# Cross attention: query roots begun on ScalarE, and tile 0's first output block ahead of tile 1's values

## What was changed

The root of the query norms is begun by ScalarE, as exp(-0.5 ln(ss/128 + eps)), and VectorE does one Newton step on it. Tile 0's root stands ahead of ScalarE's copy of the turned queries, tile 1's behind it. VectorE takes both maxima before it divides tile 0's weights; the low part of the first output block is split behind tile 0's copy and tile 1's division. The transposes signal each half of the memory tokens by itself. Tile 1's values are multiplied behind tile 0's first output block, and the two copies of tile 1's weights stand behind tile 0's high and low parts.

```
+        def act_query_root(act, i):
+            c = rs_cols(f"xq{i}")
+            act.drain()
+            act.activation(tmp[:, c], ss[:, c], ACT.Ln, scale=1.0 / P, bias=eps)
+            act.drain()
+            act.activation(rstd[:, c], tmp[:, c], ACT.Exp, scale=-0.5).then_inc(sem("query_rs0"), 1)
+
+        def dve_query_newton(v, l, i):
+            c = rs_cols(f"xq{i}")
+            v.wait_ge(sem("query_rs0"), 2 * l + i + 1)
+            v.tensor_scalar(var[:, c], ss[:, c], 1.0 / P, EPS, ALU.mult, ALU.add)
+            v.drain()
+            dve_newton(v, c)
+
+        def dve_newton(v, c):
             v.tensor_tensor(tmp[:, c], rstd[:, c], rstd[:, c], ALU.mult)
             v.drain()
             v.scalar_tensor_tensor(tmp[:, c], tmp[:, c], -0.5, var[:, c], ALU.mult, ALU.mult)
             v.drain()
             v.scalar_tensor_tensor(rstd[:, c], tmp[:, c], 1.5, rstd[:, c], ALU.add, ALU.mult)
             v.drain()
...
 (pe_cross_probs_T)
             for m in range(2):
                 for h in range(4):
                     ins = pe.transpose(psXT[i][:, m, h, :], xP[:, 4 * i + h, m * P:(m + 1) * P], ident)
-            ins.then_inc(sem("x_probs_T"), 1)
+                ins.then_inc(sem(f"x_probs_T{m}"), 1)
...
 (pe_cross)
             pe_cross_probs_T(pe, l, 0)
-            pe.wait_ge(sem("x_pT_dve"), 2 * l + 1)
-            pe.wait_ge(sem("x_pT_act"), 2 * l + 1)
-            pe_cross_out(pe, l, 0, (0, 1, 2, 3)).then_inc(sem("xo_T"), 1)
+            pe_cross_out(pe, l, 0)
             pe_cross_probs_T(pe, l, 1)
-            pe.wait_ge(sem("x_pT_dve"), 2 * l + 2)
-            pe.wait_ge(sem("x_pT_act"), 2 * l + 2)
-            pe_cross_out(pe, l, 1, (0, 1, 2, 3)).then_inc(sem("xo_T"), 1)
...
 (pe_xo)
                         .then_inc(sem("mm_done" if i else "tile0_done"), 1)
+                    if i == 0 and b == 0:
+                        pe_cross_out(pe, l, 1)
...
 (act_cross)
-                ins.then_inc(sem("xq_squares"), 1)
+                if i == 0:
+                    act_query_root(act, 0)
                 act.wait_ge(sem("x_queries_T"), 2 * l + i + 1)
                 c = slice(i * P, (i + 1) * P)
                 act.activation(headsT[:, 0:4, c], ps[:, i, :].rearrange("p (h s) -> p h s", h=4), ACT.Copy) \
                     .then_inc(sem("x_qT"), 1)
                 if i == 0:
                     act_split_to(act, cnt, s + 3)
+                else:
+                    act_query_root(act, 1)
...
-            act.wait_ge(sem("x_probs_T"), 2 * l + 1)
+            act.wait_ge(sem("x_probs_T0"), 2 * l + 1)
             act.activation(xPT[:, 0, :, 0:P], psXT[0][:, 0, :, :], ACT.Copy).then_inc(sem("x_pT_act"), 1)
             act.activation(warm, ident[:, 0:1], ACT.Silu)
             act_split_to(act, cnt, s + 4)
-            act.wait_ge(sem("x_probs_T"), 2 * l + 2)
-            act.activation(xPT[:, 0, :, P:S], psXT[1][:, 0, :, :], ACT.Copy).then_inc(sem("x_pT_act"), 1)
             for i in range(TT):
                 act.wait_ge(sem("xo_T"), 2 * l + i + 1)
                 c = slice(i * P, (i + 1) * P)
                 act.activation(hT_hi[:, 0:4, c], psXO[:, i, :, :], ACT.Copy).then_inc(sem("xo_H"), 1)
+                if i == 0:
+                    act.wait_ge(sem("x_probs_T0"), 2 * l + 2)
+                    act.activation(xPT[:, 0, :, P:S], psXT[1][:, 0, :, :], ACT.Copy).then_inc(sem("x_pT_act"), 1)
...
 (dve_cross)
                 if i == 0:
-                    v.wait_ge(sem("xq_squares"), 2 * l + 1)
-                    dve_rsqrt(v, "xq0", P)
-                    v.drain()
+                    dve_query_newton(v, l, 0)
             dve_cross_max(v, l, 0)
-            v.wait_ge(sem("xq_squares"), 2 * l + 2)
-            dve_rsqrt(v, "xq1", P)
-            v.drain()
+            dve_query_newton(v, l, 1)
+            dve_cross_max(v, l, 1)
             dve_cross_probs(v, l, 0)
-            dve_cross_max(v, l, 1)
-            dve_split_to(v, cnt, s + 3)
-            v.wait_ge(sem("x_probs_T"), 2 * l + 1)
+            v.wait_ge(sem("x_probs_T1"), 2 * l + 1)
             v.tensor_copy(xPT[:, 1, :, 0:P], psXT[0][:, 1, :, :]).then_inc(sem("x_pT_dve"), 1)
             dve_cross_probs(v, l, 1)
-            v.wait_ge(sem("x_probs_T"), 2 * l + 2)
-            v.tensor_copy(xPT[:, 1, :, P:S], psXT[1][:, 1, :, :]).then_inc(sem("x_pT_dve"), 1)
+            dve_split_to(v, cnt, s + 3)
             for i in range(TT):
                 v.wait_ge(sem("xo_H"), 2 * l + i + 1)
                 c = slice(i * P, (i + 1) * P)
                 v.tensor_tensor(hT_lo[:, 0:4, c], psXO[:, i, :, :], hT_hi[:, 0:4, c].bitcast(F32), ALU.subtract) \
                     .then_inc(sem("xo_L"), 1)
                 if i == 0:
+                    v.wait_ge(sem("x_probs_T1"), 2 * l + 2)
+                    v.tensor_copy(xPT[:, 1, :, P:S], psXT[1][:, 1, :, :]).then_inc(sem("x_pT_dve"), 1)
                     dve_split_to(v, cnt, s + 4)
```

More of the change, by code:

```diff
@@ L155, in build @@
         w_router = sb("w_router", [P, KC, N_EXP])
-        st = sb("st", [P, 225])
+        st = sb("st", [P, 226])
         n_iter = sb("n_iter", [1, 2], I32)
@@ L184, in build @@
         warm = st[:, 224:225]
+        eps = st[:, 225:226]
         def bc(ap, shape):
@@ L486, in dve_heads_newton @@
         def dve_heads_newton(v, l):
-            c = rs_cols("heads")
             v.wait_ge(sem("heads_rs0"), l + 1)
+            dve_newton(v, rs_cols("heads"))
+        def act_query_root(act, i):
[11 more added lines that the diff above has]
+        def dve_newton(v, c):
             v.tensor_tensor(tmp[:, c], rstd[:, c], rstd[:, c], ALU.mult)
@@ L1342, in pe_cross_probs_T, with pe_cross_out @@
                     ins = pe.transpose(psXT[i][:, m, h, :], xP[:, 4 * i + h, m * P:(m + 1) * P], ident)
-            ins.then_inc(sem("x_probs_T"), 1)
-        def pe_cross_out(pe, l, i, heads):
-            for h in heads:
+                ins.then_inc(sem(f"x_probs_T{m}"), 1)
+        def pe_cross_out(pe, l, i):
+            pe.wait_ge(sem("x_pT_dve"), 2 * l + i + 1)
+            pe.wait_ge(sem("x_pT_act"), 2 * l + i + 1)
+            for h in range(4):
                 for m in range(2):
@@ L1349, in pe_cross_out @@
                                     xPT[:, m, h, i * P:(i + 1) * P], start=m == 0, stop=m == 1)
-            return ins
+            ins.then_inc(sem("xo_T"), 1)
         def pe_cross(pe, l):
@@ L1562, in act_cross @@
                 for h in range(4):
-                    ins = act.activation(sc[:, 5120 + h * P:5120 + (h + 1) * P], xq_n[:, i, h * P:(h + 1) * P], ACT.Square,
-                                         accum_out=ss[:, 4 * i + h:4 * i + h + 1])
-                ins.then_inc(sem("xq_squares"), 1)
+                    act.activation(sc[:, 5120 + h * P:5120 + (h + 1) * P], xq_n[:, i, h * P:(h + 1) * P], ACT.Square,
+                                   accum_out=ss[:, 4 * i + h:4 * i + h + 1])
+                if i == 0:
+                    act_query_root(act, 0)
                 act.wait_ge(sem("x_queries_T"), 2 * l + i + 1)
@@ L2060, in dve_program @@
             cnt = Count()
+            v.memset(eps, EPS)
             for l in range(L):
```

## The program it belongs to

```
def rmsnorm(x, g):
    return x * lax.rsqrt(jnp.mean(x * x, axis=-1, keepdims=True) + EPS) * g

def cross_attention(xn, memn, w_q, w_kv, w_o, q_gain, k_gain):      # 4 heads of 128
    q = rmsnorm((xn @ w_q).reshape(B_, S_, H_X, XHEAD_DIM), q_gain)
    k, v = _split(memn @ w_kv, ...)
    k = rmsnorm(k.reshape(B_, M, H_X, XHEAD_DIM), k_gain)
    s = jnp.einsum('bshd,bmhd->bhsm', q, k) * XHEAD_DIM ** -0.5
    p = jax.nn.softmax(s, axis=-1)
    o = jnp.einsum('bhsm,bmhd->bshd', p, v)
    return o.reshape(B_, S_, H_X * XHEAD_DIM) @ w_o
```

## The kernel as it stood

| | |
|---|---|
| median of 3 runs | 1763.83 us (1763.53 to 1764.64) |
| span of the profiled execution | 1760.4 us |
| TensorE busy | 1702.5 us, 97% |
| VectorE busy | 1391.7 us, 79% |
| ScalarE busy | 1104.0 us, 63% |
| chain that ended last | TensorE 83%, VectorE 8%, ScalarE 3% |
| cross attention behind the queries, layer 0 | about 257.4 to 276.8 us |
| the same, layer 1 | about 724.0 to 743.8 us |

### Profiler output for the unedited kernel

How to read it: one execution, slowest core, us unless ns; L and a number is a source line. 1 busy time by engine, 2 the same in 40 slices (tenths; PEclk the granted TensorE clock), 3 DMA queues, 4 the chain that set the end, 5 groups by cost and what they waited for, 6 DMA issues and landing times.

```text
span 1760.4 us, 22594 instructions
## 1 busy us (share of the span) xinstructions
PE 1702.5 (97%) x7816; PEld 1366.5 (78%) x7816; DVE 1391.7 (79%) x1367; ACT 1104.0 (63%) x1076; POOL 92.9 (5%) x73
## 2 busy tenths in 40 slices
PE   7999898999999999899999999999999999999999
PEld 5777777888777787777888888888888888888876
DVE  5799767545477987668898888888888888888897
ACT  4646355443355453557777777777777777777765
POOL 1100110000001001010000000000000000000440
PEclk9999999999999999999999999999999999999999
DMA  8533494554455335349999999999999999999985
GB/s 301 215 104 130 176 364 149 212 191 169 150 182 182 120 138 204 134 173 399 366 381 366 366 381 369 366 383 365 364 385 363 381 363 368 380 367 366 409 340 195
DMA packets 74113, 498.14 MB, mean 283 GB/s; under 512 B 8256, under 2 KB 9024, under 8 KB 17872
## 3 DMA queue, kind: packets, MB, share of 16 engines
q1 hardware_dynamic: 66560, 467.60, 69.4%
q0 software_dynamic: 7360, 29.87, 4.6%
q10 hardware_dynamic: 144, 0.03, 0.0%
HBM read 481.73 MB, written 15.73 MB: 283 GB/s over the span
## 4 chain that ended last, share of the span: by engine, by line
PE 83%; DVE 8%; ACT 3%; issue 2%; DVEq 2%; DMA 2%; POOL 0%; ACTq 0%; POOLq 0%; SPq 0%
PE ps L588 26%; PE ps L582 26%; PE ps L578 25%; DVE w_lo L416 3%; PE ps L804 1%; ACT w_hi L411 1%; DVE w_lo L1022 1%; PE ps L508 1%; PE ps L1348 1%; DMA rows_of_experts<-scratch,row_no 1%; DVE st L1673 0%; DMA z<-rows_of_experts 0%; DVEq L1676 0%; PE ps L1271 0%; DMA raw<-in_layer_tiles 0%
## 5 line engine op out<-in xcount | busy, mean ns | idle before, releaser
L1022 DVE TENSOR_TENSOR w_lo<-raw,w_hi 128x2048 fp32r<-128x2048 f32 x168 | 391.6, 2332 | 65.9 <-ACT w_hi L939 65.8
L578 PE MATMUL ps<-w_hi,hT_hi 128*128 128x512 f32 (+1 forms) x1520 | 427.1, 403 | 10.4 <-ACT hT_hi L550 4.6
L1022 DVE TENSOR_TENSOR w_lo<-z,w_hi 128x2048 fp32r<-128x2048 f32 x168 | 386.8, 2304 | 45.8 <-ACT w_hi L939 44.7
L588 PE MATMUL ps<-w_lo,hT_hi 128*128 128x512 f32 (+1 forms) x1520 | 413.2, 394 | 7.2 <-DVE w_lo L416 7.1
L582 PE MATMUL ps<-w_hi,hT_lo 128*128 128x512 f32 (+1 forms) x1520 | 413.0, 394 | 1.0 <-DVE hT_lo L557 0.9
L939 ACT ACTIVATE w_hi<-z 128x2048 fp32r<-128x2048 f32 x168 | 321.7, 1915 | 43.2 <-PE ps L588 38.3
L588 PEld LDWEIGHTS ps<-w_lo,hT_hi 128*128 128x128 f32 x1520 | 283.5, 189 | 77.3 <-DVE w_lo L416 9.9
L582 PEld LDWEIGHTS ps<-w_hi,hT_lo 128*128 128x128 f32 x1520 | 284.1, 189 | 70.2 <-DVE hT_lo L557 2.1
L939 ACT ACTIVATE w_hi<-raw 128x2048 fp32r<-128x2048 f32 x168 | 321.0, 1911 | 25.5 <-PE ps L588 25.5
L578 PEld LDWEIGHTS ps<-w_hi,hT_hi 128*128 128x128 f32 x1520 | 272.5, 189 | 67.8 <-ACT hT_hi L550 5.5
L416 DVE TENSOR_TENSOR w_lo<-raw,w_hi 128x2048 fp32r<-128x2048 f32 (+2 forms) x111 | 248.3, 2242 | 77.0 <-ACT w_hi L411 75.2
(11 more groups left out here) (295 smaller groups left out, 993.8 us busy)
## 6 DMA issues: line engine op xcount, KB each, us to landing
z<-in_moe_tiles SPq DMA_DIRECT2D x168, 1024.0 KB, 4.9
raw<-in_moe_tiles SPq DMA_DIRECT2D x168, 1024.0 KB, 4.9
raw<-in_layer_tiles SPq DMA_DIRECT2D x68, 1024.0 KB, 4.9
raw<-in_dense_tiles SPq DMA_DIRECT2D x33, 1024.0 KB, 4.8
rows_of_experts<-z POOLq DMA_DIRECT2D x1, 8704.0 KB, 40.6
raw<-in_layer_tiles SPq DMA_DIRECT2D x8, 512.0 KB, 3.4
z<-rows_of_experts POOLq DMA_DIRECT2D x8, 512.0 KB, 8.1
rows_of_experts<-z POOLq DMA_DIRECT2D x7, 512.0 KB, 6.8
```

The source lines that it names most:

```text
L578: pe.matmul(acc, hi[:, k, cols], wh, start=start and j == 0, stop=False)
L588: ins = pe.matmul(acc, hi[:, k, cols], wl, start=False, stop=stop and j == len(hk) - 1)
L1022: v.tensor_tensor(w_lo[:, ring, :], moe_raw(p), w_hi[:, ring, :].bitcast(F32), ALU.subtract) \
```

## On the chip

The edit hardly moved the run time (+0.49%).

The changed kernel takes 1772.47 us (median of 5 runs, 1770.93 to 1774.57) against 1763.83 us (1762.87 to 1765.32) for the kernel before: ratio 1.0049, 95% interval 1.0038 to 1.0060. It is slower by 0.49%. The profiled executions span 1769.9 and 1760.4 us, so 9.5 us more.

What follows compares the result with a forecast made beforehand. Projections around cross attention were taken as bound by TensorE at full clock, so the output blocks' ends count. Losses of 0.15 and 0.5 us per layer, 2 x 0.65 = 1.3 over 1763.8, gave 1765.1 us, range 1761.8 to 1769.0.

Steps and rivals of the forecast that it cites:

- The sum's sign: Both layers' cross attention: slower, 0.65 us lost per layer, 2 x 0.65 = 1.3 us over 1763.8.
- that only the ends of the output blocks in cross attention count: Projections before and after cross attention are bound by TensorE at full clock, so when tile 0's and 1's output blocks end counts.
- The table loads: Cross attention, ScalarE: logarithm then exponential for each tile load a table each, 1.28 us; four loads per layer, 5.1 us.
- The low clock: Cross attention, TensorE: idle about 5 us instead of two stretches under 3 keeps the clock low longer; 0.5 us per layer.
- The new order: Cross attention: tile 0's first output block fills the 0.78 us wait for tile 1's copy, leaving about 0.15 us lost per layer.

## Looking back

### Why the prediction was wrong

Forecast were 1765.1 us, a range of 1761.8 to 1769.0 and most likely no difference; measured were 1772.5 us, 0.49% slower. The sum's sign was right, but the loss it gave, 1.3 us, was less than a sixth of the 8.6 measured.

**Main cause.** Moving the query root from VectorE to ScalarE made the loss: with the root back on VectorE and everything else of the change kept, the kernel took 1762.1 us against 1772.5. It did so at two places. Of the 9.5 us between the two profiled executions, 6.2 arise at the start of the expert part and 2.4 in the two cross attentions. Another 1.0 us lies in the router between layer 1's cross attention and the row numbers; it does not come from the root, for it is there with the root back on VectorE too.

**The step that failed: that only the ends of the output blocks in cross attention count.** The forecast put nothing on all that follows. It is the same work, but VectorE's stream of instructions had changed, and a pause of 0.42 us, which before fell just behind the row numbers of the expert routing, now falls some 11 us ahead of them, so that it no longer holds back what comes behind them. VectorE's 2.27 us weight split therefore began 0.01 us ahead of GpSimd's first row scatter instead of 0.33 us after it. The scatter took 3.19 us instead of 1.06 and ended 0.90 us after SyncE had begun to issue the next weight transfers, where it had been out 1.57 us ahead of them; none of its rows moved in the 4.5 us behind the row numbers, where all of them had. TensorE waited 4.88 us for the gathered rows instead of 1.38, and its clock was at the lower level (1.2 GHz, granted clock 0.50) from 805.4 to 812.2 us. From the row numbers to the first turned chunk behind those rows it was 39.5 us instead of 33.3. Two runs show it from both sides: 0.7 us of filler on VectorE ahead of the split in the changed kernel gave 33.4 us there and 1768.0 us in all; four tiny GpSimd fills ahead of the scatter in the kernel before gave 39.6 us there and 1769.3 us in all, against 1764.0, with cross attention within 0.3 us of what it was; 1.1 us of that delay are the fills themselves. The Trainium skill (GPSIMD Engine Reference, section "Key points") says that GpSimd shares its SBUF interfaces with VectorE and contends with VectorE instructions that have two SBUF inputs. The split is one. The traces agree: every scatter that began inside a split ended 0.8 to 0.95 us after that split did.

**The table loads: right.** The forecast was two loads of 1.28 us for each tile's root, 3.1 us in all, tile 0's query copy at 257.2 us, tile 1's root ending at 264.4 and the second exponentials hardly moved. They came at 257.5, 264.7 and 267.2, with 0.25 us of it from a later start of the stage. With the root back on VectorE each cross attention is 2.2 us shorter, which is what the root on ScalarE costs, the clock's part included; the two were not separated.

**The low clock: right in kind, too small.** The forecast allowed 0.5 us per layer for TensorE's longer idle stretch. It stood idle for 5.06 us in one piece, and half clock lasted 10.2 us instead of 6.8: the transposes of tile 0 took 1.97 us against 1.68, its values 3.78 against 3.40, the transposes of tile 1 1.73 against 1.04. Tile 0's values began 1.4 us later within the stage, not 0.9. With five idle products on TensorE in that idle stretch the clock stayed at full, the stage was 2.6 us shorter in each layer, table loads and all, and the kernel took 1766.5 us. The loss per layer was 1.4 and 1.0 us where 0.65 was forecast. The router behind layer 1's cross attention, where half clock lasted some 10 us instead of 7, took 1.0 us more; it was not in the forecast at all. It took as long with the root back on VectorE (19.15 us, before 18.12), and 18.15 us with the five idle products, so the table loads are not its cause.

**The new order: right.** The forecast was that tile 0's output block would fill the 0.78 us wait for tile 1's copy. It did, and with the root on VectorE the two cross attentions are 0.8 and 1.3 us shorter than before; the router takes 1.0 us of that back. Even so that kernel is not measurably faster than the one before (ratio 0.9992, 0.9983 to 1.0002).

What held up the rows can be read from the traces. Counted from the row numbers, the last scatter ended only 0.9 us later than before (11.05 against 10.13 us), but GpSimd's fetch of the expert's rows, which waits until all scattered rows have landed, went out 3.3 us later (24.14 against 20.84), and the rows came 3.5 us later. In the three kernels with the short expert start the first scatter ended 1.6 to 2.0 us before SyncE issued the next weight transfers, and 142 to 144 packets of GpSimd's queue moved in the 4.5 us behind the row numbers; in the three with the long one it ended 0.9 us after that issue, and none moved. That the turn lost to the weights makes the delay is read from these six traces; no run moved the weight transfers alone.

What stays open is why VectorE pauses where it does. The pause stands behind the row numbers in the three kernels whose root is VectorE's twelve steps, and earlier in the router in the three with the root on ScalarE. Each of the nine such pauses between 700 and 776 us in the six traces is followed, 0.5 to 0.8 us after its end, by a transfer of 8 KB on a queue that the profile calls "instruction" (q14). That suggests that the pause belongs to the loading of instructions, and that its place depends on how many come ahead of it; but the queue has such transfers without a pause too, and no run tried it. Open too is why the router's stretch of half clock lasts 7 us in some kernels and 10 in others.

### What to carry to other kernels

Before a chain is moved from one engine to another, look past the stage for places where two engines start long work within a few tenths of a microsecond of each other: a scatter issued by GpSimd should be kept, by an order that is written down and not by luck, ahead of VectorE's long operations on two SBUF tensors, and ahead of the large transfers that would share the DMA engines with it. A logarithm and an exponential in turn on ScalarE cost two table loads unless the trace of this very build shows otherwise. And an idle stretch of TensorE is to be priced with the half clock behind it; here five idle products gave back 2.6 us per layer, where the root on ScalarE had cost 2.2. The kernel with the root on VectorE has a stretch of half clock there as well, so they may pay there too; that was not tried.

### What was not expected of the hardware

- A first indirect scatter takes 1.05 us when it starts 0.33 us ahead of a 2.27 us VectorE split, and 3.19 us when it starts 0.01 us after it: 0.34 us in the start of one instruction decide over two microseconds there, and over some six by the time TensorE has the rows and its full clock again.
- Adding 0.7 us of work to VectorE made the kernel about 4 us faster; adding 1.1 us to GpSimd made another 5.3 us slower.
- The expert start took 33.2 to 33.4 us in three kernels and 39.5 to 39.7 us in three others, with nothing in between.
